# A two-layer decoder trunk on eight cores: the even layer's loads, norms and small steps in another order

**Profiler page.** How to read it: one execution, slowest core, us unless ns; L and a number is a source line. 1 busy time by engine, 2 the same in 40 slices (tenths; PEclk the granted TensorE clock), 3 DMA queues, 4 the chain that set the end, 5 groups by cost and what they waited for, 6 DMA issues and landing times.

```text
span 1899.1 us, 29229 instructions; the slowest of 8 cores (1889.5 to 1899.1 us)
## 1 busy us (share of the span) xinstructions
PE 1779.3 (94%) x10994; PEld 855.0 (45%) x10994; DVE 845.1 (44%) x1485; ACT 609.5 (32%) x1112; POOL 114.4 (6%) x176
## 2 busy tenths in 40 slices
PE   4798889998999999899999999999899999999996
PEld 1354334444444545444444444444444444444444
DVE  3455356445351242141387777454534324123246
ACT  2453656665211101101122122456531110110154
POOL 2010000010110100000100001001011000000000
PEclk9899889999999999999999999999999999999998
DMA  9764363544955553331350003544394424131013
GB/s 212 161 112 93 63 133 59 88 70 65 144 73 84 79 76 55 51 59 20 42 93 3 1 1 59 92 69 81 52 138 68 74 34 67 28 43 31 1 47 134
DMA packets 99292, 135.50 MB, mean 71 GB/s; under 512 B 7058, under 2 KB 71058, under 8 KB 98356
## 3 DMA queue, kind: packets, MB, share of 16 engines
q0 software_dynamic: 80144, 98.71, 34.5%
q1 hardware_dynamic: 17572, 32.65, 6.0%
q10 hardware_dynamic: 1440, 2.28, 0.4%
HBM read 210.33 MB, written 14.58 MB: 118 GB/s over the span
## 4 chain that ended last, share of the span: by engine, by line
PE 85%; ACT 4%; DVE 4%; DMA 3%; issue 3%; SPq 1%; DVEq 0%; POOL 0%; ACTq 0%; POOLq 0%
PE pb L637 81%; DMA xS<-x_st 1%; DMA W<-cv 1%; SPq L457 1%; PE pb L790 1%; PE pb L877 1%; DVE hA L1700 1%; DMA xT<-wv_x 1%; PE pb L971 1%; ACT W L1386 0%; PE pb L992 0%; PE pb L768 0%; ACT hA L1239 0%; DVE hA L2092 0%; PE pb L1101 0%
## 5 line engine op out<-in xcount | busy, mean ns | idle before, releaser
L637 PE MATMUL pb<-hA,slots 128*128 128x512 bf16 x4456 | 986.0, 381 | 15.3 <-DVE hA L1700 8.6
L637 PEld LDWEIGHTS pb<-hA,slots 128*128 128x128 bf16 x4456 | 433.8, 98 | 537.8 <-issue 36.3
L637 PE MATMUL pb<-W,slots 128*128 128x512 bf16 (+1 forms) x1456 | 310.5, 374 | 11.2 <-DVE hA L2092 5.8
L1495 ACT ACTIVATE W<-pb 128x512 f32<-128x512 f32 x168 | 100.3, 597 | 684.1 <-PE pb L637 669.4
L1987 DVE TENSOR_TENSOR W<-W,pb 128x512 bf16<-128x512 f32 x168 | 115.1, 687 | 458.2 <-PE pb L637 438.0
L2009 DVE TENSOR_TENSOR xT<-xT,pb 128x512 f32<-128x512 f32 (+1 forms) x264 | 174.1, 670 | 110.3 <-PE pb L637 110.0
L637 PEld LDWEIGHTS pb<-W,slots 128*128 128x128 bf16 x1456 | 141.6, 98 | 172.6 <-issue 16.4
L1700 DVE SCALAR_TENSOR_TENSOR hA<-xT,prm,W 128x512 bf16<-128x512 f32 x192 | 130.8, 745 | 99.9 <-ACT W L1262 99.9
L637 PE MATMUL pb<-slots 128*128 128x512 bf16 x512 | 113.1, 379 | 2.7 <-DVE xT L1718 2.7
L1718 DVE TENSOR_TENSOR xT<-xT,pb 128x512 f32<-128x512 f32 x128 | 82.9, 682 | 44.2 <-PE pb L637 44.1
L1239 ACT ACTIVATE hA<-xT 128x4096 bf16<-128x4096 f32 (+1 forms) x27 | 83.7, 3108 | 34.6 <-DMA xT<-x_t 17.4
(11 more groups left out here) (237 smaller groups left out, 1210.3 us busy)
## 6 DMA issues: line engine op xcount, KB each, us to landing
W<-ckt POOLq DMA_DIRECT2D x32, 512.0 KB, 5.2
W<-cv POOLq DMA_DIRECT2D x32, 512.0 KB, 6.8
slots<-w_gate POOLq DMA_DIRECT2D x12, 768.0 KB, 10.2
slots<-w_up POOLq DMA_DIRECT2D x12, 768.0 KB, 15.1
slots<-w_down POOLq DMA_DIRECT2D x6, 1536.0 KB, 23.6
W<-W SPq DMA_DIRECT2D x96, 67.5 KB, 5.9
xT<-x_t SPq DMA_DIRECT2D x6, 1024.0 KB, 10.4
slots<-w_in_odd POOLq DMA_DIRECT2D x10, 512.0 KB, 11.1
```

Of the source, the lines that this page charges most:

```text
L637: inst = p.e.matmul(out, lhsT=l, rhs=r, start=start and i == 0, stop=stop and i == n - 1)
L1495: p.e.activation(out=silu_buf(p), in_=bk(("g", l, f, t))[:, :], func=AF.Silu).then_inc(*T.tick("a_silu", (l, f, t), frees=("g", l, f, t)))
```

**Starting point.**

- median of 3 runs: 1901.52 us (1899.7 to 2103.4)
- the profiled execution: 1900.7 us
- its span on the slowest core (core 2): 1899.1 us
- spans of the eight cores: 1889.5 to 1899.1 us
- granted TensorE clock of the cores: 0.976 to 0.979
- PE busy: 1779.3 us, 94%
- DVE, ACT, POOL busy: 845.1, 609.5, 114.4 us

**Computes.**

```
h  = rmsnorm(x)
p  = h @ w_in_even                       # 1024 -> 3 x 512: a, g, z
za = a * sigmoid(g)                      # causal depthwise conv of 31 taps over za
ya = silu(layernorm(conv(za)))           # over the 512 channels
yb = pool(z) @ pool_b_w * scale          # windows 2, 4, 8, 16
x += concat(ya, yb) @ w_out_even
h  = rmsnorm(x); q = h @ wq; attention with keys and values mem @ wk, mem @ wv
```

**Patch.** It orders the even layer anew.

- **Loads.** SP starts xS ahead of xT[0], and xT[1] waits for Win[:, 1] instead of Win[:, 0]. POOL holds Win[:, 1] to Win[:, 3] back until xT[0] has landed, and memT, kvw and Wout_e until xT[1] has. xT[2] and xT[3] are started by POOL, behind the first two kvw and behind the last one, and no longer by SP.
- **Tile 1.** Its sum of squares is put between the two halves of tile 0's conv, its first quarter behind the whole conv, in the form that starts as the pieces of h come.
- **Keys and values q = 6, 7** are moved into the projection of tile 2, between the second and third quarter.
- **The sample.** The norm of its input comes first. Conv sum, layernorm, pool and output projection are spread over tile 3's norm, conv and projection; act_ln_sample is now a generator of four steps. The output projection comes right behind tile 3's projection, the next norm of the sample right behind tile 1's.
- **SwiGLU of layer 0.** The affine_select stands ahead of the last unit's weight loads, and DVE's cast of wsf three steps (f) later.

```diff
@@ sp_prog
+            e.dma_start(out=xS[:], in_=x_st[:, :, :]).then_inc(*T.land("d_xsmp", 0))
             for s in range(4):
                 e.dma_start(out=xT[0][:, 2 * s:2 * s + 2, :], in_=x_t[0, :, 2 * s:2 * s + 2, :]).then_inc(*T.land("d_x%d" % s, 0))
-            e.dma_start(out=xS[:], in_=x_st[:, :, :]).then_inc(*T.land("d_xsmp", 0))
-            p.wait_ge("d_win0", 0)
+            p.wait_ge("d_win1", 0)
...
                 for half in range(2):
                     sp_z4(p, t, half)
-                if t == 0:
-                    p.wait_ge("v_hist", "all")
...
-                if t == 1:
-                    p.wait_ge("m_kv", 7)
-                    p.wait_ge("v_vp0", 7)
...
@@ pool_prog
+            p.wait_ge("d_x3", 0)
             for c in (1, 2, 3):
                 e.dma_start(out=Win[:, c], in_=win_e[c]).then_inc(*T.land("d_win%d" % c, 0))
...
+            p.wait_ge("d_xt1", 0)
             e.dma_start(out=memT, in_=mem_t[:, :, :]).then_inc(*T.land("d_mem", 0))
             pool_kvw(p, 0)
+            pool_w(p, Wout_e, w_out_even[0], 0, 1024, "d_wout", 0)
             pool_kvw(p, 1)
-            pool_w(p, Wout_e, w_out_even[0], 0, 1024, "d_wout", 0)
+            p.wait_ge("v_hist", "all")
+            for k in (0, 4):
+                e.dma_start(out=xT[2][:, k:k + 4, :], in_=x_t[2, :, k:k + 4, :]).then_inc(*T.land("d_xt2", 0))
             for q in range(2, 8):
                 pool_kvw(p, q)
+            p.wait_ge("m_kv", 7)
+            p.wait_ge("v_vp0", 7)
+            for i in range(2):
+                p.wait_ge("d_stg%d" % i, 6 + i)
+            for k in (0, 4):
+                e.dma_start(out=xT[3][:, k:k + 4, :], in_=x_t[3, :, k:k + 4, :]).then_inc(*T.land("d_xt3", 0))
...
@@ pool_ffn
+                if l == 0 and u == LAST:
+                    p.wait_ge("d_wsf", 0)
+                    p.e.affine_select(out=wsf, ...).then_inc(*T.tick("p_wsf", 0))
@@ pe_prog
+            pe_rms(p, "mix0", S)
...
-            pe_rms(p, "mix0", S)
             pe_in(p, 0)
+            pe_pool(p, 0, (0, 1, 2))
+            pe_conv(p, 0, (0, 1))
             pe_rms(p, "mix0", 1)
-            pe_in(p, 1, (0,))
-            pe_pool(p, 0)
-            pe_conv(p, 0)
-            pe_in(p, 1, (1, 2, 3))
+            pe_pool(p, 0, (3,))
+            pe_conv(p, 0, (2, 3))
+            pe_in(p, 1)
...
                 if t == 2:
                     T.drop("evs")
+                    pe_ln(p, "a", S)
                 pe_rms(p, "mix0", t + 1)
...
+                if t == 2:
+                    pe_pool_sample(p)
                 pe_in(p, t + 1)
                 if t == 1:
                     pe_in_sample(p)
-                    pe_kv(p, 0, 6)
-                    pe_kv(p, 0, 7)
+            pe_out_sample(p, "m0", Wout_e, yS)
             pe_rms(p, "x0", 0)
             pe_out(p, "m0", Wout_e, yTe, 2)
             pe_pool(p, 3)
             pe_conv(p, 3)
             pe_rms(p, "x0", 1)
-            pe_ln(p, "a", S)
-            pe_pool_sample(p)
+            pe_rms(p, "x0", S)
...
@@ pe_in
-                if t and c == (1 if t == 1 else 0):
+                if t and c == 0:
                     pe_ln(p, "a", t - 1)
+                if t == 2 and c == 1:
+                    pe_kv(p, 0, 6)
+                    pe_kv(p, 0, 7)
@@ act_prog
             for t in (1, 2):
+                if t == 2:
+                    sample = act_ln_sample(p, "a", aS[3], ..., ("v_sconv", S))
+                    next(sample)                 # copy and square of the conv sum
                 act_sq(p, "mix0", t + 1)
+                if t == 2:
+                    next(sample)                 # mean and its square
                 act_rstd(p, "mix0", t + 1)
+                if t == 2:
+                    next(sample)                 # waits for v_lnt, then Ln, Exp
...
                 act_pooly(p, t)
                 act_conv(p, t)
                 if t == 2:
+                    p.wait_ge("m_pool", S)
+                    ... four evictions of the sample's pool
                     act_sq(p, "x0", 0)
-                act_in(p, t + 1)
+                act_in(p, t + 1, sample=sample if t == 2 else None)   # 4th step behind act_lny(p, 2)
@@ dve_prog
             dve_in(p, 0)
             dve_h(p, "mix0", 1)
-            dve_in(p, 1, (0,))
             dve_hist(p)
-            dve_in(p, 1, (1, 2, 3))
+            dve_in(p, 1)
...
                 dve_h(p, "mix0", t + 1)
...
+                if t == 2:
+                    dve_ln_sample(p, "a", aS[3])
+                    dve_pool_sample(p)
                 dve_in(p, t + 1)
                 if t == 1:
                     dve_in_sample(p)
-                    dve_kv(p, 0, 6)
-                    dve_kv(p, 0, 7)
+                    dve_sconv(p)
+            dve_out_sample(p, "m0")
             dve_h(p, "x0", 0)
@@ dve_side
+            yield
+            yield
+            yield
             p.wait_ge("p_wsf", 0)
```

More of the change, by code:

```diff
@@ L620, in pool_ffn @@
             for u in range(2, len(UNITS)):
+                if l == 0 and u == LAST:
+                    p.wait_ge("d_wsf", 0)
+                    p.e.affine_select(out=wsf, in_=wsf, pattern=[[0, 4], [1, 128]], compare_op=ALU.is_ge, fill=0.0, base=0,
+                                      channel_multiplier=-1).then_inc(*T.tick("p_wsf", 0))
                 if l == 0 and u in (4, 5, 6):
@@ L761, in pe_in @@
                 p.wait_ge("d_win%d" % c, 0)
-                if c == 0 and t == 0:
-                    b = [p.bank(("ev", 0, 0, k)) for k in "agz"]
+                if c == 0 and t < 2:
+                    b = [p.bank(("ev", t, 0, k)) for k in "agz"]
                     for kc in range(8):
-                        p.wait_ge("v_h", ("mix0", 0, kc))
+                        p.wait_ge("v_h", ("mix0", t, kc))
                         for i, k in enumerate("agz"):
@@ L792, in pe_conv, with pe_pool @@
                 i.then_inc(*T.tick("m_conv", (t, c)))
-        def pe_pool(p, t):
+        def pe_pool(p, t, gs=PT4):
             p.wait_ge("d_poolw", 0)
-            for g in range(4):
+            for g in gs:
                 p.wait_ge("v_pooled", (t, g))
@@ L1174, in act_prog @@
                 if t == 2:
+                    p.wait_ge("m_pool", S)
+                    for g in range(4):
+                        i = e.activation(out=yS[:, 4 + g, :], in_=bk("pools")[:, g * NS:(g + 1) * NS], func=AF.Identity, scale=prm[:, C_PBS + g:C_PBS + g + 1])
+                    i.then_inc(*T.tick("a_pooly", S, frees="pools"))
                     act_sq(p, "x0", 0)
[L1176 removed]
+                act_in(p, t + 1, sample=sample if t == 2 else None)
                 if t == 1:
                     act_in_sample(p)
[L1179 to L1180 removed]
             act_rstd(p, "x0", 0)
@@ L1287, in act_side, with act_in @@
                 yield
-        def act_in(p, t, cs=range(4)):
+        def act_in(p, t, sample=None):
             e = p.e
-            for c in cs:
+            for c in range(4):
                 p.wait_ge("m_even", (t, c, "g"))
@@ L1300, in act_in @@
                     act_ln(p, t - 1)
+                if c == 1 and t == 2:
+                    act_kv(p, 0, 6)
+                    act_kv(p, 0, 7)
                 if c == 2 and t == 3:
                     act_lny(p, 2)
-            if 0 < t < 3 and 3 in cs:
+                    next(sample)
+            if 0 < t < 3:
                 act_lny(p, t - 1)
@@ L1726, in dve_out_sample, with dve_in @@
                 *T.tick("v_add", (n, S), frees=("out", n, S)))
-        def dve_in(p, t, cs=range(4)):
+        def dve_in(p, t):
             e = p.e
-            if t and 0 in cs:
+            if t:
                 for half in range(2):
@@ L1734, in dve_in @@
                 p.wait_ge("v_zbh", t - 1)
-            if 0 in cs:
-                e.tensor_copy(out=za[:, :, 0:30], in_=zaH[:])
-                e.tensor_copy(out=zb[:, :, 0:15], in_=zbH[:]).then_inc(*T.tick("v_zh", (t, "in")))
-            for c in cs:
+            e.tensor_copy(out=za[:, :, 0:30], in_=zaH[:])
+            e.tensor_copy(out=zb[:, :, 0:15], in_=zbH[:]).then_inc(*T.tick("v_zh", (t, "in")))
+            for c in range(4):
                 b = bk(("ev", t, c, "a"))
@@ L1745, in dve_in @@
                     dve_lnvar(p, t - 1)
+                if t == 2 and c == 1:
+                    dve_kv(p, 0, 6)
+                    dve_kv(p, 0, 7)
                 if t and c == 2:
```

70 lines of the change are left out of this document (26 added, 44 removed).

**Predicted.** PE was taken to bound the kernel, busy 94% of the span, its waits mostly in the even layer. Terms -5, -10.9 and -8 us took 1900.7 to 1876.8, say 1877 us; range 1862 to 1892.

**Effect.** The edit saved 0.7% of the run time.

The changed kernel takes 1888.4 us in the median of its runs, before 1901.5; the ratio is 0.993, interval 0.991 to 0.995. That is 13 us gained where 24 were forecast: inside the range, 11 us off its centre. The profiled execution took 1886.97 us.

The account below looks back on a forecast made before the run.

Parts of the forecast that it names:

- The start: First projection: PE starts at 23.6 us, 6.8 us earlier, without waiting for weights; tile 0's projection ends at 47.0.
- Tile 0's conv and tile 1's first quarter: Early even layer: Z4's second half lands at 68.7 us and sets the quarter, which ends at 80, 5 us earlier.
- The slow end: Front of even layer: at 110 GB/s from 30 us, copies at 82.7 and quarter at 92.3, 7.4 us lost.
- Rival 2: Tile 1: transfers, not SP's issue, set it; states and copies queue behind later xT[1], +7.4 us, total 1889; chance 0.18.
- From tile 2 to the queries: Middle of even layer: xT[3] earlier and the sample's steps spread out, sum -10.9 us, ends -18 and +2.
- conv of tile 2: Tile 2's conv: Z4 no longer late, but 4.1 us wait for the sample's layernorm bank behind dve_h; -1.7 us.
- clock: Tile 2 to queries: PE runs slower after the new waits of 4.1 and 5.9 us; +3.0 us (0 to 6).
- tile 1's SiLU without q = 6, 7 over it: Before tile 1's output projection: SiLU loses 3.7 us of PE work to hide under, 0.9 us of wait.
- Rival 1: Even layer: the added waits do not come, the sample's chain and SP's transfers being quicker; 1865 us, chance 0.17.
- Rivals 3 and 4: POOL's queue: busy DVE keeps xT[3] late, 1889 us, chance 0.11; or all held-back loads are slow, 1914, chance 0.04.
- SwiGLU: Layer 0 near 800 us: PE's 5.45 us wait and the low clock behind it go; -8 us (-5.4 to -8.2).
- signs of error: Wait for Win, PE gap over 3 us before tile 3's sum of squares, or conv waits on Z4 after tile 0.

Follow-up runs that it names:

- xT[3] alone: Kernel before with only q = 6, 7 inside tile 2's projection and xT[3] issued by POOL behind the last kvw; median 1892.1 us, ratio 0.996.
- pe_out_sample late: Changed kernel with the sample's layernorm ahead of tile 3's h and pe_out_sample behind tile 2's output projection; ratio 0.990.

**Why the prediction was right and wrong.**

**The start** was right: 22.9 us on core 2 against 23.6 (22.4 in the median), and tile 0's projection ended at 46.9 against 47.0. The held-back weights cost 0.93 us at the last quarter; I had said none.

**Tile 0's conv and tile 1's first quarter** is the step that failed. The order of events was as said: the second half of Z4 sets the quarter, by its transfer and not by its issue. The mis-sized term is when it lands, 76.6 instead of 68.7; 5 and 6 us for what follows are 6.1 and 5.4. The quarter ends at 88.0, not 80: 8 of the 9 us by which core medians miss the sum. I had taken 152 GB/s for SP's queue from 16.1 to 43.4 us of before, where POOL's queue moved only 2.46 MB beside it; SP's 5.8 MB from 28 to 76.6 us are 119 GB/s, and 46 in their last 15 us beside POOL's 2.42 MB. The slow end (110 GB/s, 82.7) held it. What I should have seen is in the change itself: the total up to 80 us is the same 15 MB, so queues that the gates leave short of work (125 GB/s on core 2 from 20 to 30 us, before 196) must end later. Opening the gates gave 3.4 us of the 8 back, with PE starting 10 us later, and holding Wout_e back alone 9.1.

**Rival 2** is right in kind: states and copies queue behind the later xT[1] and share the flow. Its price is not: the quarter ends 3.1 us later than before, not 7.4, and that its 1889 lies within 1 us of the median is partly luck: the profiled execution took 1887.0. The Trainium skill (DMA: Bandwidth & Descriptors, Queues, rings and completion order) says that an engine serves the queues that have work in turn. The trace agrees from 50 to 61.3 us of core 2, where SP's queue moved 1.35 MB and POOL's 1.20, and in that the copies on SP's queue were in by at least 7.5 us sooner once POOL's queue held 2.6 MB less; how the engines took turns no run here shows.

**From tile 2 to the queries**, on core 2:

| step | forecast | measured |
|---|---|---|
| to the end of tile 3's sum of squares | -9.7 | -5.6 |
| conv of tile 2 | -1.7 | +1.1 |
| tile 3's projection | +0.5 | +0.1 |
| up to tile 2's output projection | +5.4 | +6.2 |
| output projection, waits and conv of tile 3 | -2.9 | -6.4 |
| to the queries | -3.0 | -3.0 |
| queries to scores | -2.5 | -2.2 |
| clock | +3.0 | in the rows above |
| sum | -10.9 | -9.8 |

Here the steps were right in kind. The conv's wait is 4.14 for a forecast 4.1, ends with dve_h as said, and goes when the layernorm is put ahead of it; the wait for the sample's SiLU is 5.13 for 5.9. The clock's 3.0 was 4.5 against the durations that the other terms had assumed, inside its 0 to 6: +2.9 in tile 1's output projection (16.83 for 13.98), +2.8 in the conv (6.48 for 3.64), +1.7 in the sum of squares behind pe_out_sample (3.57 for 1.89), and back -1.4 and -1.5 in tile 2's output projection and tile 3's conv. Against the kernel before nothing was lost to the clock: from tile 2's projection to the scores PE is busy 127.8 us at a mean of 0.92, before 128.9 at 0.90. The term that was mis-sized is tile 1's SiLU without q = 6, 7 over it: 2.78 us (3.16 on core 0) instead of 0.9. With the clock it makes all that the first row misses. So PE, not the squares, set the sum of squares; the squares themselves were where I put them, the start 0.3 us behind the casts that wait for dve_sconv.

**Rival 1** fell with those waits. **Rivals 3 and 4** fell on POOL's queue: xT[3] landed in 8.2 us beside a DVE that was busy almost without a pause, against the 10.4 reckoned on SP's, and Win's quarters kept step but for 0.93 us. The Trainium skill (SBUF — State Buffer, SBUF: two separate sides) warns that POOL cannot write a DMA's descriptors while DVE runs an operation in a mode that takes their shared port. The trace shows no such delay here, with DVE working on f32 tiles in 0.68 to 0.71 us each; whether these operations are of that mode, no run shows.

**SwiGLU.** The wait and the clock behind it are gone as said: matched matmul by matmul on core 2, the change gains 7.9 us at that place, for a forecast 8. The 9.2 of the whole rest are a sum of more, none of it forecast: 1.9 us are lost by 508 us, most of it at the longer wait near 450 us, and 1.4 and 1.5 come back near 1188 us of before, where 8 matmuls behind the same wait of 1.38 took 2.94 before and take 1.89 now, and at 1416 us, where PE's wait for a load fell from 1.40 to 0.27. With SwiGLU undone the loss near 450 us stays and the two later gains go, so by that run SwiGLU's part is worth 11. That the whole rest came near the 8 is in part luck.

Of the prediction's signs of error, two came true: a PE wait for Win, and a gap of about 3 us ahead of tile 3's sum of squares, though in front of the output projection.

**What to carry to other kernels.**

Where transfers bind, as up to 80 us here, an early start of the compute is worth nothing (33.1 and 22.4 us for the first projection, and q = 0 at 101.3 and 104.7): hold back only what is needed last, and never so that a queue runs empty; loads of the first need must not wait for one another. Before a step is moved, ask which buffer or bank its result frees and what stands in front of it in the order of the engine that frees it: a 0.2 us step behind a 5.4 us one cost 6 us here. When work is taken out of a place, look up which wait it covered there.

**What the runs showed of the hardware that was not expected.**

- A small load's landing depends on its place in the queue: xS, 64 KB, landed in 2.6 us as SP's first load, and st_dt of the same size in 24.4 us behind others.
- Issuing took longer with other loads still ahead in the same queue: the 32 copies took SP 26.3 us in the median of the cores while xT[1] and the states were still on their way, 22.9 with the states behind the copies, and 21.5 in the kernel before.
- The same gap costs differently. Behind 2.78 us without work, 64 matmuls of an output projection took 16.83 us on core 2 of the change and 15.39 on core 0 of the kernel with xT[3] alone; behind 2.25 us they took 15.66 in the earlier trace rows and 13.97 with pe_out_sample late. Without a gap it is 13.98, so a short wait costs between nothing and 2.9 us of the lower clock level (1.2 GHz), and no single row gives its price.
